# A 64-row triangular inverse doubled in 32-wide squares with one join, on one Trainium2 core

## The edit

The levels now work only inside the 32x32 squares on the diagonal, with four products of 32 rows and 32 columns for each head (two chunks, two squares each) in place of two of 64. Four levels bring the squares to blocks of 32, and a corner product joins two squares into 64 in place of the fifth level. E is gone: VectorE transposes T in 32x32 blocks to get the next X (`turned_x`, `inverse_x`), and the first X comes the same way instead of by a TensorE product with the identity. All eight heads go as one group. The identity is written into Ab once, and a predicated copy keeps it there. In the order of the step, the last chunk's softmax scaling and its transposes move from the end of one step into levels 1 and 2 of the next, the first chunk's scores before T of level 3, its logits before the mask of level 4, its exponentials after the copy of level 3, and the transposes of v and the keys behind P of level 4.

```diff
-SCHEDULE = [("p10", 0), ("p11", 2), ("o1^", 4), ("e10", 1), ("t10", 0), ...
+SCHEDULE = [("p1", 0), ("cen^", 5), ("t1", 2), ("pt1^", 6), ("pm1^", 4), ("vt", 7), ("p2", 1), ("o1^", 4), ("t2", 3),
...
+        pool.memset(Ab[:, 1:3], 0.0)
+        pool.tensor_copy(Ab[:, 0], self.v["id2"][:].unsqueeze(1).to_broadcast([P, 8, 64]))
...
             def level_p(j, l):
+                name = f"p{l}"
+                pe.wait_ge(x_ok.sem, x_ok.n(j, l - 1))
+                pe.wait_ge(f.read_of(name), f.before(name, j))
+                for h in range(8):
+                    for i in range(4):
+                        x = X[square[i], h, within[i]] if l == 1 else Xs[square[i], h]
+                        mm = pe.matmul(out(name)[square[i], 32 * h:32 * h + 32], Ab[square[i], 0, h, within[i]], x, start=True, stop=True)
+                mm.then_inc(full(name), 1)
+            def level_t(j, l):
...
+                        mm = pe.matmul(out(name)[square[i], 32 * h:32 * h + 32], Pm[square[i], h], xt, start=True, stop=True)
+            def corner_p(j):
...
+                for h in range(8):
+                    for e in range(2):
+                        first, second = square[2 * e], square[2 * e + 1]
+                        mm = pe.matmul(out("p5")[second, 32 * h:32 * h + 32], Ab[first, 0, h, 32:64], Xs[first, h], start=True, stop=True)
+            def corner_t(j):
...
+                        mm = pe.matmul(out("t5")[chunk[e], 32 * h:32 * h + 32], P5[second, h], XTs[second, h], start=True, stop=True)
# TensorE's step
                 level_p(j, 1)
-                    attend(j - 1, 1)
-                level_et(j, 1)
+                    out_centre(j - 1, j)
+                level_t(j, 1)
-                    out_centre(j - 1, j)
+                    turn_probs(j - 1, 1)
                 values(j)
                 level_p(j, 2)
+                    attend(j - 1, 1)
+                level_t(j, 2)
                     prep_kk(j + 1)
-                level_et(j, 2)
+                level_p(j, 3)
+                scores(j, 0)
+                level_t(j, 3)
+                    out_var(j - 1, j)
+                level_p(j, 4)
                 turn(j, "tr_v", v_in(j))
                 turn(j, "tr_a", ARs[j % 2][:, :, 0:P])
-                level_p(j, 3)
-                    out_var(j - 1, j)
-                level_et(j, 3)
-                scores(j, 0)
-                level_p(j, 4)
+                level_t(j, 4)
                 bonus(j)
-                level_et(j, 4)
+                corner_p(j)
                 solve(j)
-                level_p(j, 5)
+                corner_t(j)
                     out_gate(j - 1, j)
-                level_et(j, 5)
...
-                    invert_start(j + 1)
-                    turn_probs(j, 1)
# ScalarE
             def inverses(j, l):
+                act.wait_ge(x_ok.sem, x_ok.n(j, l))
+                t = out(f"t{l}")[:, 0:256].rearrange("p (h c) -> p h c", c=32)
+                if l == 4:
+                    act.activation(XT[:, :, 0:32], t, ACT.Copy, scale=lvl[:, 224:225])
+                act.activation(XTs[:], t, ACT.Copy).then_inc(read(f"t{l}"), 1)
# VectorE
+            def inverse_x(j):
+                dve.wait_ge(xt0_ok.sem, xt0_ok.n(j, 1))
+                dve.transpose(X[:].rearrange("p h c -> p (h c)"), XT[:].rearrange("p h c -> p (h c)")).then_inc(x_ok.sem, 1)
+            def turned_x(j, l):
+                dve.wait_ge(f.full_of(name), f.nth(name, j))
+                dve.transpose(Xs[:].rearrange("p h c -> p (h c)"), out(name)[:, 0:256]).then_inc(x_ok.sem, 1)
...
                 products(j, 1)
+                    normalise(j - 1, 1)
+                    prep_rk(j)
+                turned_x(j, 1)
                     prep_kk0(j + 1)
                 products(j, 2)
+                turned_x(j, 2)
+                products(j, 3)
                     prep_scan(j + 1)
-                products(j, 3)
+                turned_x(j, 3)
                     prep_ke0(j + 1)
+                logits(j, 0)
                 products(j, 4)
-                logits(j, 0)
+                turned_x(j, 4)
+                products(j, 5)
```

More of the change, by code:

```diff
@@ L478, in phase_heads @@
         enL, SQ, BB, KE = (buf(n, [P, 512]) for n in "enL SQ BB KE".split())
-        tri, lvl, reset, id2 = buf("tri", [P, 2 * 64]), buf("lvl", [P, 6, 64]), buf("reset", [P, 512]), buf("id2", [P, 64])
+        tri, lvl, reset, id2 = buf("tri", [P, 2 * 64]), buf("lvl", [P, 225]), buf("reset", [P, 512]), buf("id2", [P, 64])
         rk_bd, tiny = buf("rk_bd", [P, 4, P]), buf("tiny", [P, 1])
@@ L488, in phase_heads @@
         Ak = w_stage[:].rearrange("p a k c -> p (a k c)")[:, 0:3 * 512].rearrange("p (x h c) -> p x h c", x=3, h=8)
-        X, XT, Pm = buf("X", [P, 8, 64]), buf("XT", [P, 8, 64]), buf("Pm", [P, 8, 64])
+        X, XT, P5 = buf("X", [P, 8, 64]), buf("XT", [P, 8, 64]), buf("P5", [P, 8, 64])
+        Xs, XTs, Pm = buf("Xs", [P, 8, 32]), buf("XTs", [P, 8, 32]), buf("Pm", [P, 8, 32])
         WU = buf("WU", [P, 8, P])
@@ L563, in gpsimd @@
         pool.memset(self.v["vms"][:], 0.0).then_inc(self.zeroed.sem, 1)
+        Ab, lvl = self.v["Ab"], self.v["lvl"]
+        pool.memset(Ab[:, 1:3], 0.0)
         pool.wait_ge(self.masks_in.sem, 64)
+        pool.tensor_copy(Ab[:, 0], self.v["id2"][:].unsqueeze(1).to_broadcast([P, 8, 64]))
+        pool.tensor_copy(self.v["P5"][:, :, 32:64], lvl[:, 192:224].unsqueeze(1).to_broadcast([P, 8, 32])).then_inc(self.zeroed.sem, 1)
     def weights(self, dve):
@@ L612, in tensor @@
         pe.transpose(bank[3][:, 256:336], self.ck, ident[0:80, 0:80]).then_inc(self.st_t.sem, 1)
-SCHEDULE = [("p10", 0), ("p11", 2), ("o1^", 4), ("e10", 1), ("t10", 0), ("e11", 3), ("t11", 2), ("cen^", 5), ("vt", 7),
[4 rows of a table removed]
+SCHEDULE = [("p1", 0), ("cen^", 5), ("t1", 2), ("pt1^", 6), ("pm1^", 4), ("vt", 7), ("p2", 1), ("o1^", 4), ("t2", 3),
+            ("kk'", 6), ("asq", 6), ("p3", 0), ("s0a", 4), ("s0b", 7), ("t3", 2), ("var^", 6),
+            ("p4", 1), ("tr_v", 4), ("tr_a", 7), ("t4", 3), ("bon", 6), ("p5", 0), ("z", 4), ("t5", 1),
+            ("gate^", 5), ("s1a", 7), ("s1b", 6), ("tr_b", 0), ("tr_k", 2),
             ("wu0", 1), ("wu1", 3), ("pt0", 4), ("pm0", 7), ("q0", 1), ("q1", 3), ("tg0", 0), ("tg1", 2), ("o0", 6),
[2 rows of a table removed]
+            ("ab0'", 4), ("ab1'", 7), ("st0", 0), ("ak0'", 6), ("ak1'", 5), ("y0", 1), ("zw''", 4), ("za''", 7), ("st1", 2), ("y1", 3)]
 SKIPPED = "s0a s0b pt0 pm0 o0".split()
@@ L674, in tile_heads @@
     ARs, Bt, Kt, bh, kh, Z2, L2, enL, SQ, KE, BB, RK, elc = (v[k] for k in "ARs Bt Kt bh kh Z2 L2 enL SQ KE BB RK elc".split())
-    AZ, btok, ktok, vtok, Ab, Ak, X, XT, Pm, WU = (v[k] for k in "AZ btok ktok vtok Ab Ak X XT Pm WU".split())
+    AZ, btok, ktok, vtok, Ab, Ak, X, XT, P5, Xs, XTs, Pm, WU = (
+        v[k] for k in "AZ btok ktok vtok Ab Ak X XT P5 Xs XTs Pm WU".split())
     Tr, Qm, Ha, Hb, Hs, Hp, ys, yq = (v[k] for k in "Tr Qm Ha Hb Hs Hp ys yq".split())
@@ L684, in tile_heads @@
     ez.per, ke_ok.per = 3, 2
-    one_ok, xt0_ok, diag_ok = sem("one_ok", 2), sem("xt0_ok", 2), sem("diag_ok")
+    xt0_ok, x_ok, diag_ok = sem("xt0_ok", 2), sem("x_ok", 5), sem("diag_ok")
     yq_ok, yrs, yg_ok, yb_ok = (sem(n) for n in "yq_ok yrs yg_ok yb_ok".split())
@@ L714, in o_of, with pt_of, pm_of @@
         return ("o1^", j + 1) if e else ("o0", j)
+    def pt_of(j, e):
+        return ("pt1^", j + 1) if e else ("pt0", j)
+    def pm_of(j, e):
+        return ("pm1^", j + 1) if e else ("pm0", j)
     def nth_chunk(sem_, j, e):
@@ L720, in tile_heads @@
     chunk = [slice(0, 64), slice(64, P)]
+    square = [slice(32 * i, 32 * i + 32) for i in range(4)]
+    within = [slice(32 * (i % 2), 32 * (i % 2) + 32) for i in range(4)]
     group = [slice(0, 8, 2), slice(1, 8, 2)]
@@ L783, in pairs @@
                                 mm.then_inc(full(f"{part}{hp}'"), 1)
[L785 to L790, removed]
             def heads(g):
                 return enumerate(range(g, 8, 2))
[L795 to L801, removed]
@@ L803, in level_p @@
-            def level_p(j, l):
[L805 to L830, removed]
+            def level_p(j, l):
+                name = f"p{l}"
[6 more added lines that the diff above has]
+                mm.then_inc(full(name), 1)
@@ new lines, in level_t @@
+            def level_t(j, l):
+                name = f"t{l}"
+                pe.wait_ge(f.read_of(f"p{l}"), f.nth(f"p{l}", j))
+                if l > 1:
+                    pe.wait_ge(f.read_of(f"t{l - 1}"), f.nth(f"t{l - 1}", j))
+                pe.wait_ge(f.read_of(name), f.before(name, j))
+                for h in range(8):
+                    for i in range(4):
+                        xt = XT[square[i], h, within[i]] if l == 1 else XTs[square[i], h]
+                        mm = pe.matmul(out(name)[square[i], 32 * h:32 * h + 32], Pm[square[i], h], xt, start=True, stop=True)
+                mm.then_inc(full(name), 1)
@@ new lines, in corner_p @@
```

(177 more changed lines are left out.)

## The program it belongs to

```python
def wkv_step(S, inp):
    r_t, w_t, k_t, v_t, a_t, b_t = inp
    sa = jnp.einsum('bhij,bhj->bhi', S, a_t)
    S = S * w_t[:, :, None, :] + sa[..., None] * b_t[:, :, None, :] + v_t[..., None] * k_t[:, :, None, :]
    return S, jnp.einsum('bhij,bhj->bhi', S, r_t)

p = sink_softmax(jnp.concatenate([s_meta, s_win], axis=-1), sinks)
o_r = einsum(p[..., :N_META], vm) + einsum(p[..., N_META:], vw)
out = block_output(x, o_r_recurrent, o_attention, ...)      # projection, norm, MLP
```

## Baseline

| what | before |
|---|---|
| median of three runs | 1557.0 us (1553.78 to 1557.98) |
| span of the profiled execution | 1555.5 us |
| TensorE busy over the span | 1476.7 us (95%) |
| VectorE, ScalarE, GpSimd busy | 722.2, 589.2, 150.6 us |
| matmul records | 15784 |

### Profiler output for the unedited kernel

How to read it: one execution, slowest core, us unless ns; L and a number is a source line. 1 busy time by engine, 2 the same in 40 slices (tenths; PEclk the granted TensorE clock), 3 DMA queues, 4 the chain that set the end, 5 groups by cost and what they waited for, 6 DMA issues and landing times. The chain is left out here.

```text
span 1555.5 us, 37588 instructions
## 1 busy us (share of the span) xinstructions
PE 1476.7 (95%) x15784; PEld 1408.8 (91%) x15784; DVE 722.2 (46%) x1216; ACT 589.2 (38%) x1231; POOL 150.6 (10%) x177
## 2 busy tenths in 40 slices
PE   6999999589999989989999999999999999999998
PEld 5999999577777777779999999999999999999998
DVE  6123333566666666543453444434443334444344
ACT  7442211256666666543342222332222332223321
POOL 3000000222333232132100000000000000000000
PEclk8999999799999999999999999999999999999999
DMA  7111110100000000321021110101111111101003
GB/s 191 36 49 41 45 49 13 35 3 4 4 3 4 4 17 18 85 74 65 18 83 54 55 54 27 54 27 54 54 34 47 33 48 54 54 27 54 27 0 116
DMA packets 82203, 66.67 MB, mean 43 GB/s; under 512 B 14625, under 2 KB 74187, under 8 KB 82091
## 3 DMA queue, kind: packets, MB, share of 16 engines
q1 hardware_dynamic: 80187, 64.44, 14.0%
q10 hardware_dynamic: 1840, 0.53, 0.2%
q0 software_dynamic: 64, 0.03, 0.0%
HBM read 59.60 MB, written 5.44 MB: 42 GB/s over the span
## 5 line engine op out<-in xcount | busy, mean ns | idle before, releaser
L106 PE MATMUL bank<-upper,w_first 128*128 128x384 f32 (+1 forms) x840 | 276.2, 329 | 4.3 <-DVE a_low L2052 2.9
L108 PE MATMUL bank<-upper,w_first 128*128 128x384 f32 (+1 forms) x840 | 274.5, 327 | 0.0
L2247 DVE TENSOR_TENSOR hT<-hT,bank 128x384 f32<-128x384 f32 (+1 forms) x384 | 198.4, 530 | 122.3 <-PE bank L108 119.8
L106 PE MATMUL bank<-u_hi,dw_hi 128*128 128x384 f32 (+1 forms) x768 | 250.7, 326 | 0.0
L108 PE MATMUL bank<-u_hi,dw_lo 128*128 128x384 f32 (+1 forms) x768 | 250.4, 326 | 0.0
L107 PE MATMUL bank<-u_lo,dw_hi 128*128 128x384 f32 (+1 forms) x768 | 250.3, 326 | 0.0
L2240 DVE TENSOR_TENSOR u_lo<-xn,u_hi 128x320 fp32r<-128x320 f32 (+1 forms) x96 | 51.5, 537 | 294.2 <-ACT u_hi L2202 294.2
L106 PEld LDWEIGHTS bank<-upper,w_first 128*128 128x128 f32 x840 | 158.2, 188 | 5.7 <-DVE a_low L2052 3.2
L106 PE MATMUL bank<-x_hi,w_hi 128*128 128x384 f32 (+1 forms) x480 | 160.4, 334 | 0.3 <-DVE x_lo L336 0.3
L107 PE MATMUL bank<-x_lo,w_hi 128*128 128x384 f32 (+1 forms) x480 | 158.6, 330 | 0.0
L108 PE MATMUL bank<-x_hi,w_lo 128*128 128x384 f32 (+1 forms) x480 | 158.5, 330 | 0.0
(11 more groups left out here) (294 smaller groups left out, 2566.2 us busy)
## 6 DMA issues: line engine op xcount, KB each, us to landing
w_stage<-in_w_up SPq DMA_DIRECT2D x32, 512.0 KB, 4.5
proj<-in_w_down SPq DMA_DIRECT2D x32, 512.0 KB, 4.0
proj<-in_x SPq DMA_DIRECT2D x18, 512.0 KB, 5.4
w_stage<-in_w_in SPq DMA_DIRECT2D x16, 512.0 KB, 3.8
w_stage<-in_w_in SPq DMA_DIRECT2D x8, 256.0 KB, 4.1
out_y_prompt<-w_stage SPq DMA_DIRECT2D x4, 512.0 KB, 2.6
w_stage<-in_w_out SPq DMA_DIRECT2D x6, 256.0 KB, 3.2
w_stage<-in_w_out SPq DMA_DIRECT2D x12, 128.0 KB, 3.4
```

The costliest lines, as they stand in the source:

```text
L106: pe.matmul(out, hi, x_hi, start=first, stop=False)
L108: return pe.matmul(out, lo, x_hi, start=False, stop=last)
L2247: dve.tensor_tensor(hT[:, m, c:c + n], hT[:, m, c:c + n], bank[dn_bank(b, j)][:, 0:n], ALU.add).then_inc(dn_add.sem, 1)
```

## Timing with the edit

The kernel now needs 0.54% less time.

| | before | after |
|---|---|---|
| median of five runs | 1557.84 us (1553.78 to 1558.1) | 1550.40 us (1543.74 to 1551.79) |
| ratio, with its interval | | 0.9946 (0.9928 to 0.9965) |
| span of the profiled execution | 1555.5 us | 1541.9 us |
| TensorE busy | 1476.7 us | 1452.3 us |

The kernel is faster, by 7 to 8 us in the median where 29 us were forecast. TensorE's busy time fell by 24.4 us and the span by 13.6 us only, so TensorE stands idle 10.8 us longer than before.

The account below looks back on a forecast made before the run. TensorE was taken to bound the nine steps (busy 33.8 of 37.5 us); 1.3 + 0.75 + 1.2 + 2.0 - 2.0 = 3.25 us saved a step, 29 us in nine, gave 1528 us, range 1508 to 1556 us.

Parts of the forecast that it names:

- The work that leaves TensorE: In each of nine steps, four savings on TensorE: 1.3, 0.75, 1.2 and 2.0 us, together 5.25 us.
- the pace of the small products: Levels 1 to 4: 64-record products start a record every 11 ns, saving 0.25 us in each of eight, 2.0 us a step.
- The corner in place of level 5: Two corner products with half the columns take 0.9 us together in place of level 5's two, saving 1.2 us a step.
- The first X by a product with the identity: The identity product on TensorE that starts X is removed, saving 1.3 us a step.
- the wait for its copies: TensorE's wait for the copies of the first X is removed, saving 0.75 us a step.
- The rival that made the kernel slower: Small tiles start no faster than every 28 ns: eight products take 0.9 us more each, about 1593 us; slower had chance 0.15.
- What is given back: New waits of 2.0 us a step: bare chain of P, mask, T, transpose; scaling and logits ahead in VectorE's queue.

## Review

### Why the prediction held in direction and failed in size

The change made the kernel faster (ratio 0.9946, interval 0.9928 to 0.9965), 7.4 us in the median; the prediction said 29 us, 1528 us with a range of 1508 to 1556 us. The main cause of the small gain: the change also moved one ScalarE operation, the Ln of the key norms, behind the copy of T in level 3. The variance product on TensorE needs the PSUM bank that this Ln reads, so TensorE stood idle 1.6 to 1.8 us in seven of the nine steps (11.9 us in all, against 3.0 us in the kernel before), and after five of the seven its clock was at 1.2 GHz, for 3.4 us in four steps and 6.6 us in one. With that one operation put back ahead of the copy the kernel took 1531.92 us against 1554.38 us, ratio 0.986: the gain goes from 0.54% to 1.4%, by 13.4 of the 21.6 us that were missing from the forecast.

The steps of the prediction, one by one:

- *The work that leaves TensorE, 5.25 us a step.* About 5.2 us by the rows, but right only as a sum, and by luck: the pace of the small products gave 1.0 us more than forecast, the corner 0.9 us less (both below). The first X by a product with the identity (1.3 us) is gone. So is nearly all of the wait for its copies, which was 0.75 us a step: TensorE waits 1.7 us in all for VectorE's transpose of the first X, where it had waited 6.8 us.
- *The pace of the small products.* It was taken as 11 ns a record, from 28 ns (two tiles at a time) and 15 ns (four) in the kernel before. It is 8.9 ns. P went from 1.10 to 0.75 us, and T from 1.16 (with E, 471.02 to 472.18 us) to 0.75 us: over four levels 4 x (0.35 + 0.41) = 3.0 us, where 2.0 us were forecast. (The forecast's own paces give less: 63 starts at 11 ns in place of 31 at 28 ns save 0.18 us in a P and not 0.25 us.) The rival that made the kernel slower, one record every 28 ns, did not come.
- *The corner in place of level 5.* It was put at 0.9 us; its two products take 0.69 and 1.12 us, so that 0.3 us are saved and not 1.2 us. The second one has 64 output rows in each of two tiles and starts a record only every 29 ns ((1.12 - 0.22) / 31).
- *What is given back, 2.0 us a step.* Here the prediction failed, in size and in place. It looked for new waits in VectorE's queue, at the scaling of level 1 and the logits of level 4. By the middle steps (below) 5.2 us of work left and 1.8 us were gained, so some 3.4 us came back and not 2.0 us, an estimate. From 345 to 585 us TensorE waited for VectorE not once; the waits for VectorE that did come stand in the first and the last step (9.6 us over the nine steps, against 5.0 us before). With the operation on the key factors moved behind the mask of level 4 in VectorE's order the ratio did not change (0.9944), because VectorE itself was waiting up to 2.8 us for TensorE. The wait that was missed goes through three engines: transpose on VectorE, then the copy on ScalarE (which may read T only after the transpose), then the Ln behind it, then the variance product, and P of level 4 behind that. It could have been read off the new order: who frees bank 6, and what stands ahead of that on its engine.
- *The clock.* It was not in the sum at all, so a fall of it was priced at nothing. In the kernel before it was 1.00 over 345 to 595 us; in the changed kernel it was 0.96 over 345 to 585 us. With TensorE kept busy by useless products during the same wait it was 0.99, and the ratio 0.9916: about 4.7 of the 13.4 us that the wait costs.

The length of a step is read from a product that each step has once, that of XT with AZ behind the corner. From its start in one step to its start in the next, the mean over the six middle steps is 38.29 us before (single steps take 36.6 to 40.9 us, and not 37 to 38 us throughout), 36.53 us after, and 34.70 us with the Ln put back. So without the missed wait a middle step gains 3.6 us, where the prediction had 3.25 us. In the whole time less than nine times that arrives: the last step does not gain (38.1 us before, 38.9 us after, 39.4 us with the Ln put back); there TensorE waits 3.2 us for VectorE's masks and logits with the Ln put back, as it did after the change.

What stays open: why the five executions of the changed kernel spread over 8 us (only the fastest was profiled, so the 6.7 us by which the median lies above it are in no trace); where the 8 us are that are missing from the forecast with the Ln put back, beyond the first and last steps; and what the stops inside the small products are, up to 1.2 us long, for which the profile names no other engine. The old kernel has such stops too.

### What to carry to other kernels

When instructions are put in another order, follow every PSUM bank to the operation that frees it and look at what now stands ahead of that operation on its own engine; a wait that runs through three engines is not seen from the busy shares, nor from the queue of one engine. A stage that TensorE bounds pays for an idle stretch twice where the clock falls after it (here about 4.7 us on top of the idle time), so price such a wait above its length. A chain of small operations that hides behind other work in the middle steps can stand bare in the first and the last. When a change gains less than the work that it takes away, look in the new trace for the one line whose idle time grew (here from 3.0 to 11.9 us), and move what it waits for before anything else.

### What the runs showed of the hardware

Products of 32x32 on the four diagonal tiles start a record every 8.9 ns, weight loads included, against 15 ns for 64x64 on four quadrants and 28 ns on two. The Trainium skill (TensorE: Matmul & The Clock Gate, "Why this matters for your kernels", the row on small-K matmuls) has starts at most 4 ns apart for products in distinct row groups; no run here came as low, and the measured 8.9 ns decides for f32 with 32 columns.

In the changed kernel the granted clock fell to 0.50 behind five of the seven gaps of 1.64 to 1.78 us, and not behind those that ended at 429.05 us (1.64 us) and 575.95 us (1.76 us). With the operation on the key factors moved it fell behind six of seven, and not behind the longest, 2.03 us. So in these runs the length of a gap alone does not say whether the clock falls.

The operation on the key factors takes 0.68 us in the kernel before and when it stands later, but 1.36 us on average in the changed kernel, where eight of nine begin beside GpSimd's product on L. Each of the eight ended 0.54 to 0.56 us after that product did, whether it took 0.86 or 1.63 us. The groups of the changed kernel and GpSimd's timeline in the step in which it ran from 427.83 to 429.25 us:

```profile
L1401 DVE SCALAR_TENSOR_TENSOR KE<-Z,par 128x512 f32<-128x512 f32 x9 | 12.2, 1361 | 0.0
```

```profile
427.44 1.27 POOL L1633 TENSOR_TENSOR L<-L,Z 128x512 f32<-128x512 f32 x1 [10.49 <-DVE L L1391]
```

The Trainium skill (GPSIMD Engine Reference, "1. Specifications") says that GpSimd shares its SBUF interfaces with VectorE, with contention for VectorE instructions of two SBUF inputs; the two durations agree with that. No run here took GpSimd's product away by itself, but in the kernel with the useless products the operation took 0.65 us in the step where GpSimd's product had ended before it began (567.25 and 567.58 us), and 1.63 us in the one where both began 0.2 us apart (496.98 and 497.17 us).
